# Hybrid GLA and differential-attention layer on eight cores: the residual gate of the sample tiles multiplied into all output weights on GpSimd, two head roots on ScalarE, and a new order of loads and work

**Trace summary.** How to read it: one execution, slowest core, us unless ns; L and a number is a source line. 1 busy time by engine, 2 the same in 40 slices (tenths; PEclk the granted TensorE clock), 3 DMA queues, 4 the chain that set the end, 5 groups by cost and what they waited for, 6 DMA issues and landing times.

```text
span 264.7 us, 5127 instructions; the slowest of 8 cores (255.8 to 264.7 us)
## 1 busy us (share of the span) xinstructions
PE 214.6 (81%) x1646; PEld 115.0 (43%) x1646; DVE 161.1 (61%) x331; ACT 136.2 (51%) x235; POOL 89.3 (34%) x112
## 2 busy tenths in 40 slices
PE   0034398599995999999989999999998999997950
PEld 0013154274541565545435445455544455654410
DVE  0013623649458132466479895978578888877685
ACT  0063202657655024646638454673668687878322
POOL 7960000000000006223354597797354334225000
PEclk9999999889999599999999999999999999999795
DMA  6999999999999300991110585989999932136304
GB/s 145 228 163 161 151 159 239 249 200 279 119 260 144 57 2 3 156 162 43 40 42 0 112 130 96 217 169 204 235 162 156 156 83 83 66 119 232 144 0 160
DMA packets 25530, 36.56 MB, mean 138 GB/s; under 512 B 3933, under 2 KB 18464, under 8 KB 25504
## 3 DMA queue, kind: packets, MB, share of 16 engines
q0 software_dynamic: 19104, 21.52, 51.6%
q1 hardware_dynamic: 5872, 13.66, 17.3%
q10 hardware_dynamic: 528, 1.05, 1.4%
HBM read 47.26 MB, written 5.77 MB: 200 GB/s over the span
## 4 chain that ended last, share of the span: by engine, by line
PE 59%; DMA 16%; DVE 9%; issue 6%; POOL 5%; ACT 3%; another core or an unknown queue 1%; DVEq 0%; ACTq 0%; POOLq 0%
PE psb L508 55%; DMA arena<-wab 16%; PE psb L769 3%; DVE arena L1000 2%; POOL arena L1303 1%; DVE arena L1232 1%; ACT arena L827 1%; DVE arena L1249 1%; POOL arena L1373 1%; POOL arena L1371 1%; DVE arena L1285 1%; DVE arena L1263 1%; PE psb L718 1%; POOL arena L1356 1%
## 5 line engine op out<-in xcount | busy, mean ns | idle before, releaser
L508 PE MATMUL psb<-arena 128*128 128x512 bf16 (+8 forms) x1310 | 196.8, 309 | 39.6 <-ACT arena L811 17.8
L508 PEld LDWEIGHTS psb<-arena 128*128 128x128 bf16 (+3 forms) x1310 | 96.6, 100 | 133.7 <-issue 66.9
L956 ACT ACTIVATE arena<-psb 128x1024 bf16<-128x1024 f32 x32 | 31.4, 1021 | 6.5 <-PE psb L508 6.4
L1336 POOL MEMSET arena<- 128x1024 bf16 x3 | 2.7, 951 | 84.3 <-PE psb L508 84.3
L827 ACT ACTIVATE arena<-arena 128x256 bf16<-128x256 f32 (+1 forms) x21 | 12.8, 681 | 20.2 <-DVE arena L1023 18.8
L1000 DVE TENSOR_TENSOR arena<-arena 128x512 f32<-128x512 f32 (+1 forms) x32 | 15.3, 551 | 11.5 <-ACT arena L820 11.5
L769 PE MATMUL psb<-arena 128*128 128x129 bf16 x256 | 18.5, 223 | 1.3 <-ACT arena L956 1.3
L1363 POOL TENSOR_TENSOR arena<-arena 128x512 f32<-128x512 f32 x12 | 15.8, 1328 | 11.1 <-DVE arena L1129 11.1
L1347 POOL TENSOR_TENSOR arena<-arena 128x512 bf16<-128x512 f32 (+1 forms) x12 | 13.2, 1110 | 18.4 <-DVE arena L1115 18.3
L769 PEld LDWEIGHTS psb<-arena 128*128 128x128 bf16 x256 | 15.3, 99 | 5.6 <-issue 4.0
L1106 DVE TENSOR_TENSOR arena<-psb,arena 128x512 f32<-128x512 f32 (+1 forms) x12 | 7.1, 600 | 12.0 <-ACT arena L861 11.5
(11 more groups left out here) (112 smaller groups left out, 241.1 us busy)
## 6 DMA issues: line engine op xcount, KB each, us to landing
arena<-wmod POOLq DMA_DIRECT2D x6, 1024.0 KB, 20.3
arena<-win POOLq DMA_DIRECT2D x6, 1024.0 KB, 30.3
arena<-xtm SPq DMA_DIRECT2D x6, 512.0 KB, 4.4
arena<-xT POOLq DMA_DIRECT2D x4, 512.0 KB, 41.0
arena<-xT POOLq DMA_DIRECT2D x2, 1024.0 KB, 53.8
arena<-wout POOLq DMA_DIRECT2D x2, 1024.0 KB, 9.5
yp<-arena SPq DMA_DIRECT2D x4, 512.0 KB, 4.0
arena<-wab POOLq DMA_DIRECT2D x2, 544.0 KB, 34.3
```

The lines of the kernel that those rows point to most:

```text
L508: return nc.tensor.matmul(out, lhsT=lhsT, rhs=rhs, start=start, stop=stop)
L956: a.activation(out=E[n % 4], in_=psb2(it), func=AF.Exp, scale=SCALE_ATT).then_inc(EV[it][0], 1)
```

**Old kernel.**

| what | before |
|---|---|
| median of 3 runs (lowest to highest) | 266.07 us (264.94 to 289.47) |
| the profiled execution's own time | 265.84 us |
| its span on core 7, the slowest | 264.7 us |
| spans of cores 0 to 6 | 256.9, 258.5, 263.9, 257.7, 255.8, 259.3, 257.1 us |
| TensorE busy | 214.6 us (81%) |
| VectorE busy | 161.1 us (61%) |
| ScalarE busy | 136.2 us (51%) |
| GpSimd busy | 89.3 us (34%) |
| chain that ended last, by engine | PE 59%, DMA 16%, DVE 9%, issue 6%, POOL 5%, ACT 3% |

**Reference program.**

```python
def merge_heads(o_gla, o_diff, gate, gla_gain, diff_gain, lam_init, w_out_l):
    bsz, n = gate.shape[0], gate.shape[1]
    og = rmsnorm(o_gla.astype(gate.dtype), gla_gain).reshape(bsz, n, GLA_WIDTH)
    od = (rmsnorm(o_diff, diff_gain) * (1.0 - lam_init)).reshape(bsz, n, DIFF_WIDTH)
    o = jnp.concatenate([og, od], axis=-1) * jax.nn.silu(gate)
    return jnp.einsum('blm,md->bld', o, w_out_l)

# reference(), for the sample tokens xs (the prompt tokens likewise, with c_ctx)
sh, sc, gt = adaln_params(c, w_mod[l], b_mod[l])
h = rmsnorm(xs, norm_gain[l]) * (1.0 + sc[:, None, :]) + sh[:, None, :]
gq, gk, gv, g_f, g_b, dq, dk, dv, gate = project(h, w_in[l], w_gla_alpha[l], b_gla_alpha[l])
o_gla, _, _ = gla_bidirectional(gq, gk, gv, g_f, g_b, state_gla_fwd[:, l], state_gla_bwd[:, l])
dq = apply_axial_rope(dq, rope_tables)
dk = apply_axial_rope(dk, rope_tables)
k_all = jnp.concatenate([cache_diff_k[:, l], dk], axis=1)
v_all = jnp.concatenate([cache_diff_v[:, l], dv], axis=1)
o_diff = diff_attention(dq, k_all, v_all, lam)
xs = xs + gt[:, None, :] * merge_heads(o_gla, o_diff, gate, gla_head_gain[l], diff_head_gain[l], lam_init, w_out[l])
y_sample = rmsnorm(xs, final_gain)
```

**Patch.** Diff: the order list, then the rest.

```diff
@@ work_order @@
-        ("av", 1, 2, 0), ("ap", 1, 2), ("av", 1, 3, 0), ("qk", 2, 0, 1), ("ap", 1, 3), ("qk", 2, 0, 2), ("gr", 0), ("av", 2, 0, 0), ("av", 2, 0, 1),
...
-        ("qk", 2, 3, 0), ("qk", 2, 3, 1), ("av", 2, 2, 5), ("ap", 2, 2), ("fs", 2), ("op", 3), ("oa", 3), ("hs", "s", 2), ("qk", 2, 3, 2),
-        ("qk", 2, 3, 3), ("av", 2, 3, 0), ("av", 2, 3, 1), ("fs", 3), ("fn", 2), ("qk", 2, 3, 4), ("hp", "s", 2), ("av", 2, 3, 2), ("qk", 2, 3, 5),
-        ("av", 2, 3, 3), ("av", 2, 3, 4), ("ot", "s", 2), ("fn", 3), ("av", 2, 3, 5), ("ap", 2, 3), ("hs", "s", 3), ("op", 4), ("hp", "s", 3),
-        ("oa", 4), ("op", 5), ("ot", "s", 3), ("oq", 4), ("oa", 5), ("oq", 5), ("fs", 4), ("fs", 5), ("fn", 4), ("fn", 5),
+        ("av", 1, 2, 0), ("ap", 1, 2), ("av", 1, 3, 0), ("qk", 2, 0, 1), ("ap", 1, 3), ("qk", 2, 0, 2), ("hs", 0, 1), ("gr", 0), ("qk", 2, 0, 3),
...
+        ("hs", 2, 1), ("qk", 2, 1, 2), ("qk", 2, 1, 3), ("op", 0), ("ot", 1, 1), ("wg", 0), ("hp", "s", 0), ("hp", 2, 1), ("oa", 0), ("av", 2, 1, 0),
+        ("qk", 2, 1, 4), ("qk", 2, 1, 5), ("wg", 1), ("av", 2, 1, 1), ("hs", 3, 1), ("av", 2, 1, 2), ("wg", 2), ("wg", 3), ("fs", 0),
+        ("qk", 2, 2, 0), ("op", 1), ("ot", "s", 0), ("ot", 2, 1), ("av", 2, 1, 3), ("qk", 2, 2, 1), ("qk", 2, 2, 2), ("hp", 3, 1), ("av", 2, 1, 4),
+        ("av", 2, 1, 5), ("ap", 2, 1), ("ot", 3, 1), ("av", 2, 2, 0), ("hs", "s", 1), ("av", 2, 2, 1), ("av", 2, 2, 2), ("qk", 2, 2, 3), ("oa", 1),
+        ("wg", 4), ("fn", 0), ("qk", 2, 2, 4), ("wg", 5), ("fs", 1), ("op", 2), ("qk", 2, 2, 5), ("qk", 2, 3, 0), ("av", 2, 2, 3), ("qk", 2, 3, 1),
+        ("oa", 2), ("av", 2, 2, 4), ("av", 2, 2, 5), ("ap", 2, 2), ("wg", 6), ("hp", "s", 1), ("fn", 1), ("qk", 2, 3, 2), ("wg", 7), ("op", 3),
+        ("fs", 2), ("hs", "s", 2), ("oa", 3), ("qk", 2, 3, 3), ("qk", 2, 3, 4), ("av", 2, 3, 0), ("hp", "s", 2), ("qk", 2, 3, 5), ("fs", 3),
+        ("av", 2, 3, 1), ("fn", 2), ("ot", "s", 1), ("av", 2, 3, 2), ("av", 2, 3, 3), ("av", 2, 3, 4), ("ot", "s", 2), ("av", 2, 3, 5), ("op", 4),
+        ("op", 5), ("ap", 2, 3), ("hs", "s", 3), ("fn", 3), ("hp", "s", 3), ("ot", "s", 3), ("oq", 4), ("fs", 4), ("oq", 5), ("fs", 5), ("fn", 4),
+        ("fn", 5),
...
+        ("fs", 2), ("hs", "s", 2), ("oa", 3), ("qk", 2, 3, 3), ("qk", 2, 3, 4), ("av", 2, 3, 0), ("hp", "s", 2), ("qk", 2, 3, 5), ("fs", 3),
+        ("av", 2, 3, 1), ("fn", 2), ("ot", "s", 1), ("av", 2, 3, 2), ("av", 2, 3, 3), ("av", 2, 3, 4), ("ot", "s", 2), ("av", 2, 3, 5), ("op", 4),
+        ("op", 5), ("ap", 2, 3), ("hs", "s", 3), ("fn", 3), ("hp", "s", 3), ("ot", "s", 3), ("oq", 4), ("fs", 4), ("oq", 5), ("fs", 5), ("fn", 4),
+        ("fn", 5),
@@ -124,7 +125,7 @@
 
 
 
-UNWAITED = ("sq", "st", "xn", "h", "md", "dq", "dk", "go", "av", "hs", "wu", "fs", "fn", "oa", "w8", "kh")
+UNWAITED = ("sq", "st", "xn", "h", "md", "dq", "dk", "go", "av", "hs", "wu", "fs", "fn", "oa", "wg", "kh")
 
 
 SPARE = (20, 8, 5)
@@ -206,6 +207,8 @@
                 return WHERE[("ap",) + it[1:3]]
             if k == "md":
                 return WHERE[("mt", it[1] % 2)]
+            if k == "op" and it[1] >= 4:
+                return WHERE[("oq", it[1])]
             return WHERE[it]
 
         def free_banks(it):
@@ -229,6 +232,8 @@
                     BANKS[it], BEFORE[it] = BANKS[it[:3] + (0,)], []
                 elif k == "md" and it[1] > 1:
                     BANKS[it], BEFORE[it] = BANKS[("md", it[1] - 2)], []
+                elif k == "oq":
+                    BANKS[it], BEFORE[it] = BANKS[("op", it[1])], []
                 else:
                     BANKS[one] = free_banks(one)
                     BEFORE[one] = [held[b] for b in BANKS[one] if b in held]
@@ -247,6 +252,8 @@
                 EV[it] = EV[("hp", 2 * it[1] + 1, 0)]
             if k == "md":
                 EV[it] = EV[("mt", it[1] % 2)]
+            if k == "op" and it[1] >= 4:
+                EV[it] = EV[("oq", it[1])]
 
         MM = {it: (sem("mm_" + it[0]), NTH[it]) for it in ORDER if it[0] in NBANKS}
 
@@ -286,7 +293,7 @@
         rsh = [z0.take([128, 4], F32) for _ in range(2)]
         fss = [z0.take([128, 1], F32) for _ in range(2)]
         frs = [z0.take([128, 1], F32) for _ in range(2)]
-        lnr = z0.take([128, 4], F32)
+        lnr = z0.take([128, 8], F32)
         lnf = [z0.take([128, 1], F32) for _ in range(2)]
         dd = [z0.take([128, 4, 4], F32) for _ in range(3)]
         D0 = z0.take([128, 4], F32)
@@ -385,6 +392,7 @@
         t = again(z7)
         od = [t.take([128, 2, 4, 128], F32) for _ in range(2)] + [od2]
         fgain = t.take([128, D], F32)
+        wg = [t.take([128, D], BF16) for _ in range(7)]
 
         z8 = zone(26 * 1024)
         sqb = [z8.take([128, 8, 512], BF16) for _ in range(2)]
@@ -401,7 +409,8 @@
         bmod_g = t.take([128, D], F32)
         csb = t.take([128, 8, 2, 64], BF16)
 
-        w8g = t.take([128, D], BF16)
+        wg.append(t.take([128, D], BF16))
+        wgf = [w8, xn[4], xn[5]]
         XB = [(0, 512), (512, 256), (768, 256), (1024, 512)]
         xu = [xu0, xu1[0], xu1[1], xu2]
         PIECE0 = [0, 8, 12, 16]
@@ -457,11 +466,13 @@
         PNO = {p: i for i, p in enumerate(POSTS)}
 
 
+        LATE = len(POSTS) - 2
+
         def root_done(e, n):
-            if n < len(POSTS) - 1:
+            if n < LATE:
                 e.wait_ge(sem("rsh"), n + 1)
             else:
-                e.wait_ge(sem("rshA"), 1)
+                e.wait_ge(sem("rshA"), n - LATE + 1)
 
         def row_root_done(e, n):
             if n <= 4:
@@ -777,18 +788,21 @@
                         P.wait_ge(*EV[("ot", T, 1)])
                     for nb in range(2):
                         for mc in range(8 if T < 4 else 7):
-                            if T >= 4 and mc >= 4:
-                                P.wait_ge(*EV[("ot", "s", mc - 4)])
+                            if T >= 4:
+                                P.wait_ge(sem("wg"), mc + 1)
+                                if mc >= 4:
+                                    P.wait_ge(*EV[("ot", "s", mc - 4)])
                             o_ = oT0[T][:, mc, :] if mc < 4 else oT1[:, T, mc - 4, :]
-                            ins = mm(psb(it, nb), o_, woutb[:, mc, nb * 512:(nb + 1) * 512], mc == 0, mc == (7 if T < 4 else 6))
+                            w_ = woutb[:, mc] if T < 4 else wg[mc]
+                            ins = mm(psb(it, nb), o_, w_[:, nb * 512:(nb + 1) * 512], mc == 0, mc == 7)
                         ins.then_inc(sem("op_done"), 1)
                 elif k == "oq":
 
                     T = it[1]
                     P.wait_ge(*EV[("ot", "s", 3)])
-                    P.wait_ge(sem("w8g"), 1)
+                    P.wait_ge(sem("wg"), 8)
                     for nb in range(2):
-                        mm(psb(it, nb), oT1[:, T, 3, :], w8g[:, nb * 512:(nb + 1) * 512], True, True).then_inc(sem("oq_done"), 1)
+                        mm(psb(it, nb), oT1[:, T, 3, :], wg[7][:, nb * 512:(nb + 1) * 512], False, True).then_inc(sem("oq_done"), 1)
 
 
         def act():
@@ -826,9 +840,6 @@
                         A.wait_ge(sem("xn"), 8 * b + kc + 1)
                         a.activation(out=of_block(hT, b)[:, kc, :], in_=xu[b][:, kc, :], func=AF.Identity, bias=modT[:, 0, kc, ii:ii + 1],
                                      scale=aT[:, kc, ii:ii + 1]).then_inc(sem("hA"), 1)
-                    if b == 3:
-                        A.wait_ge(sem("lam2"), 2)
-                        a.activation(out=lam2e, in_=lam2, func=AF.Exp).then_inc(sem("lam2e"), 1)
                 elif k == "gq" and mine:
                     _, j, ri = it
                     t0, nt = OWN[ri]
@@ -881,6 +892,9 @@
                     if (nb, T) == (1, 5):
                         A.wait_ge(*EV[("oA",)])
                     a.activation(out=Gt[:, T, nb * 512:(nb + 1) * 512], in_=psb(it), func=AF.Tanh, scale=0.5).then_inc(sem("tanh"), 1)
+                    if it == last("G"):
+
+                        a.activation(out=lnr[:, 4:5], in_=epsb, func=AF.Ln)
                 elif k == "gz":
                     u = it[1]
                     n = NTH[it]
@@ -889,6 +903,9 @@
                     a.activation(out=e_tm[n % 2], in_=psb(it), func=AF.Exp, scale=-1.0).then_inc(EV[it][0], 1)
                     A.wait_ge(*EV[it])
                     a.activation(out=l_tm[u], in_=e_tm[n % 2], func=AF.Ln, bias=1.0, scale=1.0).then_inc(sem("l"), 1)
+                    if u == 2:
+                        A.wait_ge(sem("lam2"), 2)
+                        a.activation(out=lam2e, in_=lam2, func=AF.Exp).then_inc(sem("lam2e"), 1)
                 elif k == "gw":
                     n = NTH[it]
                     if n > 2:
@@ -926,15 +943,15 @@
                         A.wait_ge(sem("od"), NTH[("ap", T // 2, 3)])
                         ins = a.activation(out=junk2[i], in_=od[T // 2][:, T % 2].rearrange("p h v -> p (h v)"), func=AF.Square, scale=128.0 ** -0.5)
                     ins.then_inc(sem("hsq"), 1)
```

(97 more changed lines are left out.)

**After the run.** The kernel now needs 3.0% more time.

| | before | after |
|---|---|---|
| median of the runs | 267.62 us (4 runs) | 274.43 us (4 runs, 274.25 to 274.73) |
| ratio after / before | | 1.030, 95% interval 1.024 to 1.036 |
| profiled span, slowest core | 264.7 us (core 7) | 273.3 us (core 2) |
| spans of all cores | 255.8 to 264.7 us | 267.9 to 273.3 us |
| TensorE busy | 214.6 us | 217.6 us |

A forecast was written before the change was run, and what follows sets the result against it. Bounds: the slowest core's query-weight wait, then TensorE nearly always busy until the output products, then a serial VectorE and ScalarE tail. Sum: 266.1 - 3.5 - 1.5 - 0.8 + 0.5 to 1, about 261 us, between 257 and 266.

The forecast's parts named there:

- The rival reading: Fills experiment's rival: roots and final norms late behind 19 us of GpSimd work cost the time; 270 us or more.
- The step that failed: GpSimd's eight new products, an estimated 21 us: roots behind them come 2.7 us later, costing 0.5 to 1 us.
- the way to lose: Between attention parts: GpSimd's products slow VectorE and delay roots, TensorE stalls, 268 us; slower had chance 0.09.
- The step on the query weights: Between 75 and 90 us: load ahead of five small ones removes most of core 7's 3.00 us wait, saving 3 to 4.
- The step on the tail: Last additions on VectorE: tile 5's input addition of 1.22 us and an eviction leave, saving 1.2 to 1.7 us.
- The step on the root and the table: One GpSimd root, 1.06 and 1.04 us, becomes about 0.6 us on ScalarE; perhaps 0.8 us while TensorE waits.
- its term for GpSimd: Loss of 0.5 to 1 us because roots queue behind GpSimd's products and the shared order delays TensorE.

**Why the prediction was wrong.**

**The main cause.** The change gives GpSimd eight products of 128x1024 with both operands in SBUF, 2.40 us each. While one runs, an operation of VectorE whose operands are both in SBUF stands still until the product ends: operations of 0.35 us took up to 2.45 us. VectorE then frees PSUM banks and delivers head tiles late and makes ScalarE's exponentials late, TensorE waited 2.5, 3.0 and 4.3 us between parts of the attention, and its granted clock was 0.66 on average from 225 to 240 us, a mix of its two levels, 1.2 and 2.4 GHz. The same 24 attention matmuls took 2.81 us there and 1.53 at full clock. With the products cut from 1024 columns to 8 (which leaves the gate out of the output), and nothing else changed in time-bearing work, the kernel took 258.3 us against 263.9 for the kernel before on the same chip, a ratio of 0.976 where the full change has 1.030. So the products cost 5.4% of the time, some 14 us, and turn a gain of 2.4% into a loss of 3.0%.

**Of these 14 us, what is hold and what is queue.** The rival reading was that GpSimd's roots, late behind 19 us of new work, did the damage. Fills of the same length in place of the products leave the queue as it is and read no operand. That kernel had a ratio of 0.985, with each multiplication of a head by its gate at 0.34 to 0.35 us. So the queue costs about 2 us there and, by subtraction, the hold about 12. That the two simply add up is not shown, and the queue's price is not fixed: with the products replaced by a multiplication of the same tiles by a constant, GpSimd was taken for 22.6 us, VectorE was busy only 3.7 us more than with narrow products, and the ratio was 1.004. On TensorE the full change and the kernel with narrow products compare so: from 216.3 us, where both still run level, the last output products start 15.6 us later. Waits account for 10.1 - 0.4 = 9.7 us of it, and the rest, 6.0 us by TensorE's busy time (30.05 against 24.05), are the same matmuls running slower.

**The step that failed.** The prediction did name this as the way to lose ("GpSimd's products slow VectorE and delay the roots, TensorE stalls between attention parts"), but priced it at 268 us, gave a slower kernel a chance of 0.09, and put into the sum only 0.5 to 1 us, for a root that comes 2.7 us later. This term failed: it measured some 14 us. The prediction counted GpSimd's 21 us as work beside VectorE's and asked whether GpSimd had room. The right question was which operations of VectorE it would stop. VectorE was 61% busy over the whole kernel before and nearly full in that stretch (12.7 and 12.1 us of 15 between 210 and 240 us), and TensorE waits on it for banks.

**The rows were there before.** The profile before shows the same exclusion from the other side. A root's addition on 128x4 numbers on GpSimd took 0.22 us at the least and 1.06 us at 242.01 us, ending at 243.07. VectorE ran a final normalisation with both operands in SBUF from 241.70 to 242.98:

```profile
L1371 POOL TENSOR_SCALAR arena<-arena x13: 218/228/1062, 166.6 to 242.0; 128x4 f32<-128x4 f32 x13
```

```profile
241.70 1.28 DVE L1285 SCALAR_TENSOR_TENSOR arena<-arena 128x1024 f32<-128x1024 f32 x1
```

A tiny operation that takes five times its usual length, and ends when the other engine's does, is being held and not working. The prediction quoted that 1.06 us as the price of a root, and drew nothing from it. The Trainium skill, page "SBUF — State Buffer", section "Who interferes with whom", says that a VectorE instruction with two SBUF inputs contends with a GpSimd instruction that reads SBUF, not with one that only writes it. This case agrees: held by products with two SBUF operands, free beside fills, and free where one input was in PSUM (evictions of 0.69 us in the middle of products). The same section calls the ports that the two share an exclusive lock, and says of VectorE's modes that use both pairs of ports that whoever issues first has the shared pair for the whole instruction while the other fully blocks. A block of that kind is what the two-operand product did here. A multiplication by a constant on GpSimd, which reads SBUF too, did less: six small operations took 2.43 us beside it, not 5.85, and an addition of 128x1024 took its usual 1.21 us while two such multiplications ran.

**The step on the query weights: right.** It was said that the load ahead of five small ones would take away most of the 3.00 us wait on core 7 and save 3 to 4 us. With this one line moved in the kernel before, the time fell from 263.9 to 260.1 us, ratio 0.984 (0.975 to 0.994). The wait was gone on core 7 and fell from 4.54 to 1.04 us on core 2. With the full change core 7's granted clock from 75 to 90 us is 1.00, where it was 0.84. The late rotary tables were not seen to cost anything, and a new wait of 0.84 us for weights stands on core 7 at 61.91 us.

**The step on the tail: right in kind, half in size.** The prediction expected 1.2 to 1.7 us from the tail, read from VectorE alone, as one addition of 1.22 us and an eviction that leave. The stretch from the last output matmuls to the last normalisation shrank by 0.7 us, from 7.91 to 7.21. VectorE finished its additions at 266.75 us, but ScalarE was still at the first tile's square and root and began the second square at 267.59. The gain moved into ScalarE's queue.

**The step on the root and the table.** The prediction gave 0.8 us for moving the second-last head root from GpSimd to ScalarE. ScalarE does the second-last root in 0.30 and 0.20 us with a gap, as estimated. TensorE's wait for that head was 0.78 us before and 0.44 us in the kernel with narrow products: about 0.3 us, not 0.8. The load of ScalarE's table, 1.28 us, did not vanish. It moved from 244.65 us, where no wait of TensorE was put down to it, to 195.81 us, where it stands in front of an attention exponential. TensorE's wait for that exponential, core 7 before and core 2 after:

```profile
202.28 0.39 PE L508 MATMUL psb<-arena 64*128 64x256 bf16 x4 [0.67 <-ACT arena L956]
```

```profile
198.66 0.39 PE L519 MATMUL psb<-arena 64*128 64x256 bf16 x4 [2.18 <-ACT arena L973]
```

All eight cores show it, 0.59 to 0.67 us before and 2.10 to 2.19 after, and on core 2 after the granted clock from 195 to 210 us is 0.89. So the moved table costs about 1.5 us and some clock. The prediction left it out of the sum.

**Where the gains came out by luck.** Without its term for GpSimd the prediction's sum saves 5.8 us, and with narrow products the kernel saved 5.6. The terms do not match like that: weights 3.8, tail 0.7 and root 0.3, less 1.5 for the table, are 3.3 us. Something that the prediction did not name made up for it. Before, TensorE waited 1.28 us for an attention exponential shortly before the output products (to 243.86 us on core 7, and on each other core), and with narrow products that wait is gone on every core. What the rest of the new order is worth was not separated.

**What to carry to other kernels.**

Before work goes to GpSimd because it has room, list what VectorE executes in the same stretch with both operands in SBUF. Beside a long two-operand instruction each of these can wait to its end, and it can be cheaper for VectorE to do the work itself: 9.7 us for the eight products here, against 12.9 us of holding, and a ratio to the kernel before of 1.006 against 1.030. Neither placement of the products was faster than the kernel before. If it must be GpSimd, shorter pieces soften the hold (with four pieces to a product the ratio was 1.014). A stretch in which VectorE reads from PSUM should suit it, as the evictions were not held, but no run moved the products to such a stretch. A table load that moves is not gone either: look at what waits behind it at its new place. In a profile, look at the maximum beside the median: a short operation that now and then takes as long as another engine's instruction is being held.

**What the runs showed of the hardware.**

- A two-operand product of 128x1024 float32 into bfloat16 took 2.35 to 2.54 us on GpSimd and 1.22 us on VectorE. A multiplication of the same tile by a constant took 2.77 to 3.24 us on GpSimd (median 2.79), longer than the one with two operands.
- A two-operand instruction on GpSimd held VectorE's small operations to its end (up to 2.45 us); the one with a constant let them in between (up to 1.12 us); a fill did not touch them (0.34 to 0.35 us).
- Cutting each product into four pieces raised GpSimd's own total from 19.0 to 27.1 us. The shortest piece took 0.72 us, and 32 of those are 23.0 us, so about half of the rise is that a piece costs more than a quarter of a product. The other half is pieces that took longer, up to 1.71 us, which fits GpSimd being held in turn.
- A table load on ScalarE took 1.28 us. Put in front of an attention exponential, it raised TensorE's wait for that exponential from between 0.59 and 0.67 us to between 2.10 and 2.19.
